# A decoder block with 32 experts: last weights loaded in halves and by output columns, bias products one expert later, three early stretches reordered

## The chip, the cores and the metric

The kernel runs on one core of one Trainium2 chip. The metric is the device time of one execution in microseconds (us); every run executes the whole program once.

## The reference, cut to what matters

One decoder layer on 256 tokens of width 1024, in float32. Three token mixers work side by side on the normalised input, a projection adds their gated sum to `x`, and a sparse expert layer adds its output:

```
h = rms_norm(x, g_mix)
u, v, q_b, k_b, v_b, q_m, gate_logits = split(h @ w_in)            # 1024 -> 6144
y_a = sgu_mixer(gelu(u), gelu(v), ...)                             # gated spatial unit
y_b = moba_attention(q_b, k_b, v_b, ...)                           # 8 heads of 64
y_c = memory_attention(q_m, rms_norm(mem, g_mem), w_mem_kv, ...)   # 4 heads of 128
x = x + (g_a * (y_a @ w_br_sgu) + g_b * (y_b @ w_br_moba) + g_c * (y_c @ w_br_mem)) @ w_out
h2 = rms_norm(x, g_ffn)
logits = h2 @ w_router + b_router                                  # top 4 of 32, softmax over these
per expert e: y = swiglu_clamped(h2[tokens of e] @ w_gate_up[e] + b_gate_up[e]) @ w_down[e] + b_down[e]
x = x + sum over the chosen experts of weight * y
```

`w_gate_up` is 32 x 1024 x 2048 and `w_down` 32 x 1024 x 1024, so the expert weights alone are 12.6 MB for each expert, 402.7 MB in all.

## The kernel before, in words

The program is written in one function, `build`, with one block of instructions for each engine (SP, GpSimd, ScalarE, TensorE, VectorE). The order on each engine is the order in which its block is written, and semaphores hold the engines together. "ScalarE" is ACT in the profile, "VectorE" DVE, "TensorE" PE, "GpSimd" POOL, and SP issues nearly all transfers on one queue.

**Front (to about 265 us).** 19 weight chunks of up to 2 MB pass through a ring of two buffers (`ring_a`). Each chunk is worked off in four steps (`chunk_part`): ScalarE rounds 128x1024 weights to float32r (`high_parts`), VectorE forms what the rounding left (`low_parts`), and TensorE multiplies three products of high and low parts (`step`, L859; 12 matmuls of 128x512). Four stage buffers hold the parts, so ScalarE can be four steps ahead of TensorE. The first chunk comes in pieces (L406 to L410), because the first product waits for the transposed input `x_raw` and for the first weights.

**Attention steps.** 24 steps (`HEAD_STEPS`) interleave 12 heads with six gate chunks, one step of gate weights for each. In step s, TensorE does what is due of `values`, `prob_transposes` and `scores`, then `step`; VectorE does `maxima(h)` and `reciprocals(h)` (the latter waits for the exponentials of that head); ScalarE does `prob_out`, `exps(h)`, `head_out`, `high_parts` and, in every fourth step, `gate_out` (L713), which copies a finished gate group out of PSUM. TensorE can start a gate group only when the group before last is copied out (`start_group`). Heads 0 and 1 begin in steps 0 and 1, heads 2 and 3 in steps 3 and 4. GpSimd multiplies each head's probabilities by the reciprocals (L547).

**Routing.** The router's logits, the four best experts of each token (`sel_done`), the ranks of the tokens (L1175 to L1179), and the one-hot matrix (L1503) that lets TensorE gather the tokens of an expert (`gather_mms`, L1009) from `h2`, the normalised rows that ScalarE writes in four copies (L752). `bias_mms` (L1023) starts the PSUM banks of gate and up with the expert's bias: four matmuls, one for each quarter.

**Experts (from about 265 us).** Each expert has 64 slots. Its weights come as three chunks of 4 MB into five pairs of buffers (`pair`, order in `ORDER`): the two halves of the gate/up matrix and the down matrix of the expert before. SP waits for `ring_free` (two counts a chunk, one for each half that TensorE has used, L462 and L473) and issues the next load into the pair that came free. The first ten 2 MB halves are loaded during the front (L455), the next ten half by half (`second_round`, L462), and from then on whole pairs (`loads_of`, L473). TensorE's order for an expert is: `up_chunks` (L1038, 32 matmuls a chunk in the profile, 16 in the program), `gather` of the next expert, `down_chunk` of the expert before (L1054), `hidden` transposes (L1046), `next_bias`. `scatter_back` (L1075) spreads the output of the expert two back over the tokens, and VectorE adds it to `x3` with the token's weight (`sum_up`, L1536). The products of the down bias (`bias_back`, L1120, two matmuls for each half of the tokens) stand in expert 0, one between its two chunks and one behind them; VectorE adds them in `sum_bias` (L1541).

**The end.** After the loop come expert 31's two up chunks, the down matrix of expert 30, and that of expert 31, whose load is cut into four parts (`LAST_PARTS`, L486). The down matrices are split by rows of the hidden dimension (`k`, the order of the `w_down_p` layout), so all 1024 output columns are finished together by the last part. Then ScalarE copies `ps_y` (`y_copy`), VectorE forms the rest (`y_low_part`), TensorE scatters both, VectorE adds 1024 columns of the first 128 tokens and twice 512 of the others (L1597), and three transfers write the output.

## Time and profile before

| what | value |
|---|---|
| runs (median of 3) | 1180.89 us (1180.8 to 1183.97) |
| profiled execution: its own time | 1182.38 us |
| profiled execution: span | 1180.7 us |
| TensorE matmuls busy | 1139.1 us (96%) |
| VectorE busy | 404.8 us (34%) |
| ScalarE busy | 242.4 us (21%) |
| GpSimd busy | 32.8 us (3%) |
| moved from and to HBM | 449.27 MB, mean 381 GB/s |
| chain that ended last | PE 68%, DMA 28%, ACT 2%, DVE 2% of the span |

The profile is taken of one execution. Its span runs from the first instruction to the last; the own time beside it also holds what lies around the span. A row of a timeline gives start, duration, engine, line, operation, output and inputs, shapes, and, in brackets, how long the engine had stood idle just before and what ended that. Each matmul of float32 operands stands as two in the profile, one in the program.

### The profile page before, as it was taken

What the parts mean: (1) busy time and instruction counts of PE and PEld (TensorE: products, weight loads), DVE (VectorE), ACT (ScalarE), POOL (GpSimd) and SP (SyncE); (2) the same over time, 40 slices, a digit from 0 to 9 for tenths busy, and PEclk for the clock granted to TensorE, in tenths of its full rate; (3) what the DMA queues carried; (4) which work ended last, traced back from release to release, by engine and by line L of the source; (5) the groups of instructions that cost most, each with busy time, mean ns of one, the idle gap of its engine ahead of it and who ended that gap; (6) DMA issues with size and microseconds to landing.
All of it is one profiled execution on the core that took longest, in us unless ns stands there. A gap on an engine that the chain in (4) does not pass through costs nothing.

```text
span 1180.7 us, 13100 instructions
## 1 busy us (share of the span) xinstructions
PE 1139.1 (96%) x5369; PEld 509.3 (43%) x5369; DVE 404.8 (34%) x618; ACT 242.4 (21%) x416; POOL 32.8 (3%) x44
## 2 busy tenths in 40 slices
PE   8999999999999999999999999999999999999996
PEld 7887788863333333333333333333333333333332
DVE  6766654742222333222222222222222222222223
ACT  6756466360000110001000000000000000000000
POOL 1001230200000000000000000000000000000000
PEclk9999999999999999999999999999999999999998
DMA  9553336898999999999999999999999999999994
GB/s 379 214 214 143 143 143 227 353 381 360 425 435 427 430 435 430 427 430 435 429 432 434 431 430 431 436 427 431 435 430 432 432 433 427 432 435 429 432 429 166
DMA packets 21230, 449.27 MB, mean 381 GB/s; under 512 B 2736, under 2 KB 2864, under 8 KB 4944
## 3 DMA queue, kind: packets, MB, share of 16 engines
q1 hardware_dynamic: 21056, 448.82, 90.0%
q8 instruction: 23, 0.38, 0.1%
q14 instruction: 7, 0.06, 0.0%
q10 hardware_dynamic: 144, 0.02, 0.0%
HBM read 447.78 MB, written 1.05 MB: 380 GB/s over the span
## 4 chain that ended last, share of the span: by engine, by line
PE 68%; DMA 28%; ACT 2%; DVE 2%; issue 1%; DVEq 0%; SPq 0%
PE psum L1038 24%; DMA ring_b<-in_w_gate_up 17%; PE psum L862 15%; PE psum L1054 14%; DMA ring_a<-in_w_gate_up 7%; PE psum L1009 4%; DMA ring_b<-in_w_down_p 3%; PE psum L1026 3%; PE psum L1075 2%; PE psum L1015 1%; PE psum L1046 1%; ACT stage_r L561 1%; PE psum L1020 1%; PE psum L840 1%; DVE stage_r L1315 1%
## 5 line engine op out<-in xcount | busy, mean ns | idle before, releaser
L1038 PE MATMUL psum<-ring_b,buffers 128*64 128x512 f32 x1632 | 365.3, 601 | 19.3 <-DMA ring_b<-in_w_gate_up 18.4
L1038 PEld LDWEIGHTS psum<-ring_b,buffers 128*64 128x64 f32 x1632 | 116.2, 138 | 251.9 <-issue 224.6
L1054 PE MATMUL psum<-ring_b,buffers 128*64 128x512 f32 x832 | 186.2, 600 | 2.1 <-DMA ring_b<-in_w_down_p 2.1
L1536 DVE SCALAR_TENSOR_TENSOR x_sb<-psum,wgt,x_sb 128x1024 f32<-128x1024 f32 x63 | 80.1, 1271 | 235.5 <-PE psum L1075 235.5
L862 PE MATMUL psum<-stage_r,model_r 128*128 128x512 f32 x576 | 139.9, 399 | 3.4 <-ACT gate_ca L621 2.0
L779 ACT ACTIVATE buffers<-buffers 128x512 f32<-128x512 f32 x32 | 20.2, 631 | 542.4 <-DVE buffers L1528 542.4
L862 PEld LDWEIGHTS psum<-stage_r,model_r 128*128 128x128 f32 x576 | 107.9, 190 | 28.1 <-issue 3.1
L1054 PEld LDWEIGHTS psum<-ring_b,buffers 128*64 128x64 f32 x832 | 58.3, 138 | 111.4 <-issue 111.4
L1315 DVE TENSOR_TENSOR stage_r<-ring_a,stage_r 128x1024 fp32r<-128x1024 f32 x72 | 90.4, 1274 | 46.0 <-ACT stage_r L561 46.0
L1545 DVE TENSOR_TENSOR y_parts<-psum,y_parts 128x512 fp32r<-128x512 f32 x32 | 22.1, 692 | 216.2 <-ACT y_parts L561 216.2
L1038 PE MATMUL psum<-ring_a,buffers 128*64 128x512 f32 x416 | 91.8, 594 | 3.5 <-DMA ring_a<-in_w_gate_up 3.5
L1528 DVE TENSOR_SCALAR buffers<-psum 128x512 f32<-128x512 f32 x32 | 22.1, 692 | 204.6 <-PE psum L1038 204.6
L561 ACT ACTIVATE stage_r<-ring_a 128x1024 fp32r<-128x1024 f32 x72 | 75.3, 1056 | 55.9 <-PE psum L862 51.3
L561 ACT ACTIVATE buffers<-psum 128x512 f32<-128x512 f32 (+1 forms) x36 | 21.2, 591 | 257.7 <-PE psum L1046 250.9
L1026 PE MATMUL psum<-bgu,expert_row 128*64 128x512 f32 x256 | 63.3, 616 | 0.0
L1009 PE MATMUL psum<-probs,gv_bc 128*64 128x512 f32 x256 | 60.5, 593 | 0.8 <-DVE gv_bc L1503 0.8
L1038 PEld LDWEIGHTS psum<-ring_a,buffers 128*64 128x64 f32 x416 | 29.4, 137 | 61.9 <-issue 56.5
L862 PE MATMUL psum<-stage_r,y_r 128*128 128x512 f32 x240 | 55.5, 391 | 0.5 <-DVE y_r L1328 0.4
L862 PEld LDWEIGHTS psum<-stage_r,y_r 128*128 128x128 f32 x240 | 44.8, 188 | 10.3 <-DVE y_r L1328 0.8
L1075 PE MATMUL psum<-y_parts,scatter 64*128 64x512 f32 x256 | 46.6, 443 | 2.2 <-DVE y_parts L1545 2.2
L1054 PE MATMUL psum<-ring_a,buffers 128*64 128x512 f32 x192 | 42.5, 595 | 0.0
L1532 DVE TENSOR_TENSOR buffers<-psum,buffers 128x512 f32<-128x512 f32 x32 | 34.4, 1074 | 1.1
(175 smaller groups left out, 634.9 us busy)
## 6 DMA issues: line engine op xcount, KB each, us to landing
ring_b<-in_w_gate_up SPq DMA_DIRECT2D x44, 4096.0 KB, 39.3
ring_b<-in_w_down_p SPq DMA_DIRECT2D x24, 4096.0 KB, 38.9
ring_a<-in_w_gate_up SPq DMA_DIRECT2D x12, 4096.0 KB, 38.8
ring_b<-in_w_gate_up SPq DMA_DIRECT2D x14, 2048.0 KB, 10.1
ring_a<-in_w_in_p SPq DMA_DIRECT2D x11, 2048.0 KB, 7.7
ring_a<-in_w_down_p SPq DMA_DIRECT2D x5, 4096.0 KB, 39.4
ring_a<-in_w_br_p SPq DMA_DIRECT2D x3, 2048.0 KB, 7.8
ring_b<-in_w_down_p SPq DMA_DIRECT2D x3, 2048.0 KB, 18.0
```

Of the source, the lines that this page charges most:

```text
L561: return nc.scalar.activation(dst, src, ACT.Copy, **kw)
L862: last = mm(bank[:, 512 * t:512 * (t + 1)], lhsT[a][:, c0 + c, t * P:(t + 1) * P], stages[i % STAGES][b][:, c, :], start=(first and c == 0 ...
L1009: last = mm(ps_x[SLOTS * half:SLOTS * (half + 1), :], onehot[:, t, 0:SLOTS], h2[:, t, 512 * half:512 * (half + 1)], start=(t == 0), stop=( ...
L1026: mm(bank[SLOTS * half:SLOTS * (half + 1), :], expert_row[:, q, :], bgu_sb, start=True, stop=False)
L1038: last = mm(bank[SLOTS * side:SLOTS * (side + 1), :], xg[:, x_chunk(kc):x_chunk(kc) + SLOTS], w[:, c, col + 512 * side:col + 512 * (side + ...
L1054: last = mm(ps_y[SLOTS * half:SLOTS * (half + 1), :], hT_sb[:, P * c + SLOTS * k:P * c + SLOTS * (k + 1)], w[:, c, 512 * half:512 * (half ...
L1075: last = mm(dst[:, 512 * half:512 * (half + 1)], scatter[r][rows_, t * P:(t + 1) * P], part_[rows_, :], start=(part_ is y_hi), stop=(part_ ...
L1315: v.tensor_tensor(lo, step_weights(i), hi.bitcast(F32), ALU.subtract).then_inc(lo_done, 1)
L1528: v.tensor_scalar(glu, ps_gate, LIMIT, None, ALU.min).then_inc(glu_done, 1)
L1532: v.tensor_tensor(by_chunks(act_h), by_rows(ps_up), by_rows(sig), ALU.mult).then_inc(h_done, 1)
L1536: v.scalar_tensor_tensor(x3[:, t, :], src, wgt[:, bass.ds(e + E * t, 1)], x3[:, t, :], ALU.mult, ALU.add).then_inc(summed, 1)
L1545: v.tensor_tensor(y_lo, ps_y, y_hi.bitcast(F32), ALU.subtract).then_inc(y_low, 1)
```

## The change

- **First loads.** The transposed input comes in three pieces instead of two (256, 256 and 512 KB), the first chunk's last 1 MB in two of 512 KB. The first step's rounding and its remainder are made in two halves of 512 columns, and TensorE starts its first six matmuls after the first.
- **First attention steps.** VectorE makes the maxima of heads 0 and 1 before it waits for the exponentials of head 0. ScalarE copies out gate group 0 ahead of head 2's exponentials instead of behind them.
- **Routing and first expert.** The quarters 0 and 1 of expert 0's bias stay ahead of the ranks; 2 and 3 go behind the token transposes. GpSimd makes the last of the four pieces of `h2` (`h2_last`). `bias_back` and `sum_bias` move from expert 0 to expert 1.
- **End.** Expert 31's second up chunk comes in halves, expert 30's down matrix in parts of 2, 1 and 1 MB, each with a wait of its own on TensorE. Expert 31's down matrix has a layout by output columns (`w_down_l`): the first 2 MB hold output columns 0 to 255 and 512 to 767, the second the others, in five parts. Matmuls on it have 256 columns (`last_down`); each half is copied, split, scattered and added by itself (`last_scatter`), and the output goes out in four transfers. The hidden transposes of expert 31 go between the halves of expert 30's down matrix, into the buffer `xn`.

On TensorE, around the start of expert 0 (`bgu,expert_row` are the bias products, `sel` the ranks, `probs,gv_bc` the gather, `xn` the token transposes, `ring` the up chunks, `v_bdown,gv_bc` the down bias products). Before:

```order
L1026 MATMUL psum<-bgu,expert_row 64x512 x4
L1175 MATMUL psum<-sel,before_b 128x32
L1176 MATMUL psum<-sel,ones_b 128x32
L1177 MATMUL psum<-sel,before_b 128x32
L1178 MATMUL psum<-sel,ones_b 128x32
L1179 MATMUL psum<-sel,ones_b 128x32
L1009 MATMUL psum<-probs,gv_bc 64x512 x4
L1020 MATMUL psum<-ident,gv_bc 128x128 x2
L1185 MATMUL psum<-ident,wgt 32x128 x2
L1015 MATMUL psum<-ident,xn 128x128 x4
L1038 MATMUL psum<-ring_b,buffers 64x512 x16
L1120 MATMUL psum<-v_bdown,gv_bc 128x512 x2
```

The same place of the changed kernel:

```order
L1069 MATMUL psum<-bgu,expert_row 64x512 x2
L1218 MATMUL psum<-sel,before_b 128x32
L1219 MATMUL psum<-sel,ones_b 128x32
L1220 MATMUL psum<-sel,before_b 128x32
L1221 MATMUL psum<-sel,ones_b 128x32
L1222 MATMUL psum<-sel,ones_b 128x32
L1052 MATMUL psum<-probs,gv_bc 64x512 x4
L1063 MATMUL psum<-ident,gv_bc 128x128 x2
L1228 MATMUL psum<-ident,wgt 32x128 x2
L1058 MATMUL psum<-ident,xn 128x128 x4
L1069 MATMUL psum<-bgu,expert_row 64x512 x2
L1081 MATMUL psum<-ring_b,buffers 64x512 x32
```

Two bias products have moved from ahead of the ranks to behind the token transposes, and both up chunks now follow each other without the down bias products.

On ScalarE, in the attention steps 1 to 4 (`probs,ss<-probs,ss` are the exponentials of a head, `stage_r` the rounded weights, `gate_ca` the gate group's copy, `probs<-psum` the transposed probabilities). Before:

```order
L685 ACTIVATE probs,ss<-probs,ss 128x256
L561 ACTIVATE stage_r<-ring_a 128x1024 x2
L561 ACTIVATE probs<-psum 128x384
L685 ACTIVATE probs,ss<-probs,ss 128x128
L685 ACTIVATE probs,ss<-probs,ss 128x256
L561 ACTIVATE stage_r<-ring_a 128x1024
L621 ACTIVATE gate_ca<-psum,rstd 128x512 x2
```

The same place of the changed kernel:

```order
L719 ACTIVATE probs,ss<-probs,ss 128x256
L591 ACTIVATE stage_r<-ring_a 128x1024 x2
L591 ACTIVATE probs<-psum 128x384
L591 ACTIVATE stage_r<-ring_a 128x1024
L655 ACTIVATE gate_ca<-psum,rstd 128x512 x2
L719 ACTIVATE probs,ss<-probs,ss 128x128
L719 ACTIVATE probs,ss<-probs,ss 128x256
```

The gate group's copy, with the rounding that goes with it, has moved ahead of head 2's exponentials.

On TensorE, at the end, from expert 31's second up chunk (`ring_b,buffers 64x512` are up and down products, `ident,buffers` the hidden transposes, `y_parts,scatter` the scatter). Before:

```order
L1038 MATMUL psum<-ring_b,buffers 64x512 x16
L1075 MATMUL psum<-y_parts,scatter 128x512 x4
L1054 MATMUL psum<-ring_b,buffers 64x512 x16
L1046 MATMUL psum<-ident,buffers 128x128 x4
L1075 MATMUL psum<-y_parts,scatter 128x512 x4
L1054 MATMUL psum<-ring_b,buffers 64x512 x8
L1075 MATMUL psum<-y_parts,scatter 128x512 x4
L1054 MATMUL psum<-ring_b,buffers 64x512 x8
L1075 MATMUL psum<-y_parts,scatter 128x512 x8
```

The same place of the changed kernel:

```order
L1081 MATMUL psum<-ring_b,buffers 64x512 x16
L1118 MATMUL psum<-y_parts,scatter 128x512 x4
L1097 MATMUL psum<-ring_b,buffers 64x512 x8
L1089 MATMUL psum<-ident,buffers 128x128 x4
L1097 MATMUL psum<-ring_b,buffers 64x512 x8
L1287 MATMUL psum<-ring_b,xn 64x256 x16
L1118 MATMUL psum<-y_parts,scatter 128x512 x8
L1287 MATMUL psum<-ring_b,xn 64x256 x8
L1300 MATMUL psum<-y_last,scatter 128x256 x8
L1287 MATMUL psum<-ring_b,xn 64x256 x8
L1300 MATMUL psum<-y_last,scatter 128x256 x8
```

The last down matrix is now 32 matmuls of 256 columns in place of 16 of 512, with expert 30's scatters and the first half's scatter between them.

The diff, cut to its core:

```diff
@@ SP
-            sp.dma_start(x_raw[:, 0:4, :], x_t[:, 0:4, :]).then_inc(xt_in[0], 16)
-            sp.dma_start(first[:, 0:2, :], front[0][0][:, 0:2, :]).then_inc(first_in, 16)
-            sp.dma_start(first[:, 2:4, :], front[0][0][:, 2:4, :]).then_inc(second_in, 16)
-            sp.dma_start(x_raw[:, 4:8, :], x_t[:, 4:8, :]).then_inc(xt_in[1], 16)
-            sp.dma_start(first[:, 4:8, :], front[0][0][:, 4:8, :]).then_inc(ring_full[0], 16)
+            sp.dma_start(x_raw[:, 0:2, :], x_t[:, 0:2, :]).then_inc(xt_in[0], 16)
+            sp.dma_start(first[:, 0:2, :], w_first[:, 0:2, :]).then_inc(step_in[0], 16)
+            sp.dma_start(x_raw[:, 2:4, :], x_t[:, 2:4, :]).then_inc(xt_in[1], 16)
+            sp.dma_start(first[:, 2:4, :], w_first[:, 2:4, :]).then_inc(step_in[1], 16)
+            sp.dma_start(x_raw[:, 4:8, :], x_t[:, 4:8, :]).then_inc(xt_in[2], 16)
+            sp.dma_start(first[:, 4:6, :], w_first[:, 4:6, :]).then_inc(step_in[2], 16)
+            sp.dma_start(first[:, 6:8, :], w_first[:, 6:8, :]).then_inc(ring_full[0], 16)
...
-            loads_of(TURNS, 1)
-            last_chunk = PER_EXPERT * E - 1
-            sp.wait_ge(ring_free, 2 * (last_chunk - PAIRS + 1))
+            sp.wait_ge(ring_free, 2 * (chunk_at(E - 1, 0) - PAIRS + 1))
+            sp.dma_start(pair(chunk_buffer(chunk_at(1, 0))), up_src(E - 1, 0)).then_inc(pair_full[chunk_buffer(chunk_at(1, 0))], 16)
+            for half in range(2):
+                a = slice(CHUNK * half, CHUNK * (half + 1))
+                sp.wait_ge(ring_free, 2 * (chunk_at(E - 1, 1) - PAIRS) + half + 1)
+                sp.dma_start(pair(chunk_buffer(chunk_at(1, 1)))[:, a], up_src(E - 1, 1)[:, a]).then_inc(up_tail[half], 16)
...
+            for n, (q, c0, c1) in enumerate(LAST_PARTS):
+                a = slice(CHUNK * q + 512 * c0, CHUNK * q + 512 * c1)
+                sp.wait_ge(ring_free, 2 * (LAST_CHUNK - PAIRS) + q + 1)
+                sp.dma_start(pair(chunk_buffer(LAST_CHUNK))[:, a], w_down_l[:, a]).then_inc(last_full[n], 16)
@@ GpSimd, at the end of its block
+            pool.wait_ge(x_rstd, 1)
+            nc.gpsimd.tensor_scalar(by_chunks(h2[:, 1, 512:1024]), by_rows(x3[:, 1, 512:1024]),
+                                    rstd[:, SS_X2SUM + 1:SS_X2SUM + 2], None, ALU.mult).then_inc(h2_last, 1)
@@ ScalarE
+                if s == 3:
+                    gate_out(0)
                 for h in head_at(s):
                     exps(h)
...
-                if s % 4 == 3:
+                if s % 4 == 3 and s > 3:
                     gate_out(s // 4)
@@ TensorE
-            bias_mms()
+            bias_mms((0, 1))
...
             token_transposes().then_inc(xt_done, 1)
-            up_chunks(0, 0, lambda: bias_back(0))
-            bias_back(1)
+            bias_mms((2, 3))
+            up_chunks(0, 0, None)
             gather(1)
...
-                    up_chunks(turn, r, None)
-                    gather(e + 1)
+                    up_chunks(turn, r, lambda: bias_back(0))
+                    gather(e + 1, lambda: bias_back(1))
...
+            def last_down(q, c0, c1):
+                w = pair(chunk_buffer(LAST_CHUNK))[:, CHUNK * q:CHUNK * (q + 1)].rearrange("p (c s n) -> p c s n", c=KC, s=2)
+                for kc in range(c0, c1):
+                    k, c = divmod(kc, 4)
+                    for side in range(2):
+                        last = mm(ps_last[q][SLOTS * side:SLOTS * (side + 1), :],
+                                  hT_last[:, P * c + SLOTS * k:P * c + SLOTS * (k + 1)], w[:, kc, side, :],
+                                  start=(kc == 0), stop=(kc == KC - 1))
...
+            def last_scatter(q):
+                pe.wait_ge(y_low, E + q)
+                for t in range(NT):
+                    pe.wait_ge(summed, NT * E - 1 + q + t * q)
...
+            for n, (q, c0, c1) in enumerate(LAST_PARTS):
+                pe.wait_ge(last_full[n], 16)
+                last_down(q, c0, c1)
+                if n == 1:
+                    scatter_back(E - 2, 0, (E - 2) % TURN)
+                    scatter_mms(1, (E - 2) % TURN, last_sum).then_inc(scattered, 1)
+                if n == 2:
+                    pe.wait_ge(st_out, E)
+                    last_scatter(0)
+            last_scatter(1)
@@ VectorE
+                if s == 0:
+                    maxima(0)
+                    maxima(1)
+                    reciprocals(0)
+                elif s == 1:
+                    reciprocals(1)
```

## Rows read from the trace of the kernel before

**Rows 1.** The chain in order of time, experts: start us, us, what.

```profile
695.53 39.95 DMA ring_b<-in_w_gate_up
...
753.14 40.68 DMA ring_a<-in_w_gate_up
```

**Rows 2.** Timelines of DVE and PE at the start.

```profile
7.32 1.23 DVE L1315 TENSOR_TENSOR stage_r<-ring_a,stage_r 128x1024 fp32r<-128x1024 f32 x1 [0.39 <-ACT stage_r L561]
...
8.69 22.07 PE L862 MATMUL psum<-stage_r,model_r 128*128 128x512 f32 x96 [1.38 <-DVE stage_r L1315]
```

**Rows 3.** Timelines of PE and ACT, attention steps 0 to 4.

```profile
111.17 0.93 PE L909 MATMUL psum<-attn_sb 64*128 64x128 f32 x8 [1.23 <-ACT probs L685]
...
112.03 3.02 PE L862 MATMUL psum<-stage_r,model_r 128*128 128x512 f32 x12
...
119.16 4.61 PE L862 MATMUL psum<-stage_r,model_r 128*128 128x512 f32 x12 [2.00 <-ACT gate_ca L621]
...
123.71 0.87 PE L942 MATMUL psum<-probs,attn_sb 128*64 128x256 f32 x8
...
110.14 0.40 ACT L685 ACTIVATE probs<-probs,ss 128x128 f32<-128x128 f32 x1 [2.83 <-DVE ss L1378]
```

**Rows 4.** The chain in order of time, just ahead of 119.16 us.

```profile
116.03 0.99 ACT probs L685 x4
```

**Rows 5.** Stretches: us, busy of PE, PEld, DVE, ACT, POOL, then PEclk, DMA share, GB/s.

```profile
119.40:122.80 3.40, 3.40 (x9) 2.63 (x9) 2.28 (x9) 1.08 (x5) 0.72 (x2) 0.51 0.71 198
...
1153.70:1157.00 3.30, 3.30 (x8) 1.09 (x10) 1.44 (x2) 0.00 (x0) 0.00 (x0) 0.50 0.97 402
```

**Rows 6.** Timelines of PE, DVE and ACT, routing and expert 0.

```profile
256.66 3.27 PE L1026 MATMUL psum<-bgu,expert_row 128*64 128x512 f32 x8
...
260.96 1.94 PE L1009 MATMUL psum<-probs,gv_bc 128*64 128x512 f32 x8 [0.82 <-DVE gv_bc L1503]
...
272.12 1.98 PE L1120 MATMUL psum<-v_bdown,gv_bc 32*128 32x512 f32 x4
...
258.20 0.23 DVE L1491 TENSOR_TENSOR sel<-wsT 128x64 bf16<-128x64 f32 x1
...
255.81 4.02 ACT L561 ACTIVATE probs<-x_sb,rstd 128x512 f32<-128x512 f32 x4 [0.23 <-DVE rstd L1462]
```

**Rows 7.** GpSimd by line and shape: count, busy us, mean ns, idle before.

```profile
L547 POOL TENSOR_SCALAR probs<-probs,rstd 128x256 f32<-128x256 f32 x16 | 17.4, 1091 | 11.3 <-DVE rstd L1383 11.3
```

**Rows 8.** SP issue; then size and time to landing of the issues at 321.73 and 292.02.

```profile
321.73 0.33 SPq L473 DMA_DIRECT2D ring_b<-in_w_down_p  x1
...
ring_b<-in_w_down_p SPq DMA_DIRECT2D x1, 4096.0 KB, 13.1
...
ring_a<-in_w_down_p SPq DMA_DIRECT2D x1, 2048.0 KB, 7.3
```

**Rows 9.** Timelines of PE and SP at the end; landing of the last two parts.

```profile
1143.79 7.09 PE L1038 MATMUL psum<-ring_b,buffers 128*64 128x512 f32 x32 [1.72 <-DMA ring_b<-in_w_gate_up]
...
1153.62 8.78 PE L1054 MATMUL psum<-ring_b,buffers 128*64 128x512 f32 x32 [2.08 <-DMA ring_b<-in_w_down_p]
...
1163.81 0.73 PE L1075 MATMUL psum<-y_parts,scatter 64*128 64x512 f32 x4 [0.83 <-DVE y_parts L1545]
...
1168.72 3.65 PE L1054 MATMUL psum<-ring_b,buffers 128*64 128x512 f32 x16
...
1121.77 1.75 SPq L486 DMA_DIRECT2D ring_b<-in_w_down_p  x4
...
ring_b<-in_w_down_p SPq DMA_DIRECT2D x2, 512.0 KB, 39.9
```

**Rows 10.** Costliest groups of the page (mean ns), and the last DVE row.

```profile
L1536 DVE SCALAR_TENSOR_TENSOR x_sb<-psum,wgt,x_sb 128x1024 f32<-128x1024 f32 x63 | 80.1, 1271 | 235.5 <-PE psum L1075 235.5
...
L1545 DVE TENSOR_TENSOR y_parts<-psum,y_parts 128x512 fp32r<-128x512 f32 x32 | 22.1, 692 | 216.2 <-ACT y_parts L561 216.2
...
1175.77 1.40 DVE L1597 SCALAR_TENSOR_TENSOR x_sb<-psum,wgt,x_sb 128x512 f32<-128x512 f32 x2
```

175 lines of the change are left out of this document (114 added, 61 removed).

## The prediction, made before the changed kernel ran

> **What bounds the kernel now.** I read the chain in order of time first, then the timelines where it changes hands. In the experts the chain runs along loads [rows 1]: two that end it end 58.34 us apart (753.14 + 40.68 against 695.53 + 39.95), two experts later, so an expert takes 29.17 us for 12.6 MB, 431 GB/s. TensorE is faster: it stands idle for 1.72 us before expert 31's second up chunk until a load has landed [rows 9]. So the reader is to see a stream of loads that sets the pace, and the question is from which load on it never stops. That is the load issued at 321.73 us [rows 8]. Its 4 MB landed after 13.1 us; 2 MB issued into an idle queue took 7.3, and 2 MB more at the stream's pace take 29.17 / 6 = 4.86, so alone it would have taken 12.2. It stood 0.9 us behind others, and from here on TensorE frees buffers faster than they are filled. Before it, TensorE's order sets when buffers come free, so the chain there is TensorE's.
>
> Two stretches therefore count. Whatever lets TensorE free that buffer sooner moves the whole stream. And the last byte lands near 1163.3 us: the last two of four parts issued from 1121.77 take 39.9 us in the median [rows 9]; the span ends at 1180.7, 17.4 us later. In between nothing can be won.
>
> **First loads.** VectorE's first remainder runs from 7.32 to 8.55, 1.23 us, and TensorE starts at 8.69 [rows 2]. In two halves ScalarE and VectorE each have half as much ahead of the first matmul; ScalarE's operation is of about the same length. So the start moves by between 0.6 (half of VectorE's) and 1.2 (half of both). I take 0.9, as the smaller transfers ahead also land a little sooner. Below the 0.6 lies 0.3, if the later pieces of weights hold the next steps. Two more issues on SP push its later ones back by under 1 us, and these wait in the queue anyway.
>
> **First attention steps.** TensorE stands idle twice: 1.23 us at 111.17 for head 1's exponentials, and 2.00 us at 119.16 for the copy of gate group 0 [rows 3]. Head 1's exponentials were held for 2.83 us by VectorE [rows 3], which made head 1's maxima only after head 0's exponentials; with both maxima first they can run some 2.8 us sooner, and the first wait goes. The gate's copy stood behind head 2's exponentials, which began at 116.03 [rows 4], about 1 us after the gate's last step had ended (112.03 + 3.02 = 115.05). Ahead of them it starts when that step ends and is done while TensorE does the spatial products. That is 3.2 us of idle time. After the second wait the granted clock was 0.51 for 3.4 us [rows 5], the 1.2 GHz level, and the 12 matmuls of a step took 4.61 instead of 3.02 us [rows 3]: 1.6 more. I take 4.8 us in all. Head 2's exponentials now come behind the copy; late next would be the scores of head 4. They need head 3's exponentials, which follow the copy, head 2's exponentials and VectorE's maxima and are there near 121; TensorE reaches those scores two steps after 116, near 123. Bounds: 3.2 without the clock (and under that the rival below), 5.2 with the shorter gaps that hide behind the two waits.
>
> **Routing and the first experts.** The eight bias matmuls took 3.27 us and ended at 259.93, with the ranks behind them, though the selection was there at 258.43 [rows 6]. Half of them end near 258.3, ahead of it, so the one-hot matrix and the gather at 260.96, which waited for it [rows 6], move 1.3 us up. The gather also needs all four pieces of `h2`. ScalarE's four copies ended at 259.83 (255.81 + 4.02) [rows 6]; three end at 258.8. The fourth is GpSimd's: its 128x256 product takes 1.09 us [rows 7], so 128x512 some 2.2, done at 258.0, 1.5 us before the gather. The other half of the bias fits behind the token transposes, where TensorE waited about as long for the scaled tokens. The down bias products, 1.98 us twice [rows 6], leave expert 0 and come back in expert 1, ahead of the buffer that counts: they free the buffers of the first experts up to 5 us sooner, which fills holes in the stream ahead of 321.73, but the load of 321.73 itself gets only the 1.3 us. With it goes the 0.9 us that this load stood behind others, since these are now through sooner: 2.2 us. Bounds: 0.9 (the gather gets nothing) and 4 (if the stream were set by the earlier loads). I take 2.2, the row nearest to it being that load.
>
> Against GpSimd's piece stands a rule. The Trainium skill ("GPSIMD Engine Reference", Specifications) says that GpSimd shares its SBUF interfaces with VectorE and contends with VectorE instructions that read two SBUF inputs. No row shows such an instruction beside a product of GpSimd. Were the piece to take twice as long, it would end at 260.2 and hold the gather, due at 259.7, by 0.5 us.
>
> **The end.** I count in the times of the old trace; a shift of the stream moves all of them. The stream's pace gives 4.86 us for 2 MB, so with the last byte at 1163.3 the pieces land at 1138.9 and 1143.7 (second up chunk), 1148.7, 1151.2, 1153.6 (down matrix of 30), 1156.0, 1158.4, 1160.9, 1162.1 and 1163.3 (of 31). TensorE is free for the second up chunk at 1143.79 - 1.72 = 1142.07 [rows 9] and never waits for a load again: up chunk 7.0 to 1149.1, scatter 0.7, half a down matrix 3.5 (half of 7.09), transposes 0.6, half 3.5 to 1157.4, two parts of the last matrix 3.5 to 1160.9, expert 30's two scatters 1.4 to 1162.2, the next part 1.8 to 1164.0. Here VectorE is late: two sums of 1.27 [rows 10] and a remainder of 256 columns, half of 0.69, hold the first half's scatter until 1164.6. Scatter 0.7 and the last two parts 1.8 end at 1167.1. Then half a remainder (0.35) and before it ScalarE's copy, about as long (0.3), a scatter (0.7) and two sums of 512 columns, 0.70 each [rows 10], the first beside the scatter: 1169.5. From the last sum to the end of the span it was 1180.7 - 1177.2 = 3.5 us [rows 10]: 1173.0. The old tail lost 1.72 and 2.08 us to two loads, 1.7 to the half clock after the second (8.78 for 7.09, 0.50 granted [rows 5, 9]), 0.83 to the remainder, and did the last copy, remainder, scatter and sums at full width. By these steps the gain is 7.6.
>
> What the trace does not show is a down product of 256 columns. 64 of them in the profile (32 in the program) take 7.0 us if they cost by columns: 16 of 512 took 3.65 us [rows 9], 228 ns each. At worst one of 256 costs as much as one of 512: 7 us more, all of it on TensorE's path but the 0.6 it waits for VectorE. The nearest row is the attention's products on 64 weight columns, half of them with 256 columns and half with 128: eight took 0.87 us [rows 3], against 0.68 by columns, 1.28 times; by that the 64 take 2.0 us more. Part of that row is the pipeline's fill, which a longer row of products pays once, so I take 0.6 more and a gain of 7.0. Below, nothing speaks for a gain beyond columns.
>
> The Trainium skill ("TensorE: Matmul & The Clock Gate", The mechanism) speaks against this: weight loads overlap matmuls in flight only where the row group differs. By it each of the 64 would pay its load, by that page's formula ("LDWEIGHTS") an estimated 53 ns for 64 columns, 3.4 us in all. The row of 0.87 us leaves 0.19 us for eight, 24 ns for each at most, so I don't follow it.
>
> **Sum.** 0.9 + 4.8 + 2.2 + 7.0 = 14.9 us. The profiled execution took 1182.38 us and would take 1167.5; it stands 1.5 us over the median of the runs, 1180.89, from which the sum gives **1166.0 us**.
>
> **Rivals.**
> 1. The products of 256 columns cost well over their columns, or the half clock falls into the tail, where TensorE no longer waits and each such stretch costs 1.7 us: 3 to 5 us less, 1169 to 1171. For it: the row of 0.87 us, and that the clock fell after gaps of 2 us [rows 3, 5, 9]; against: no such gap is left behind 1142. By the Trainium skill's rule on weight loads the time would be 1168.8. Chance 0.17.
> 2. The attention wait moves: head 2's exponentials, now behind the copy, hold heads 3 and 4, TensorE idles there and the clock falls again; 3 to 4 of the 4.8 us come back: 1169 to 1170. For it: the order on ScalarE; against: in the stretch of rows 5 ScalarE is busy for 1.08 and VectorE for 2.28 of 3.40 us. Chance 0.08.
> 3. The stream does not follow: the loads ahead of 321.73 are not through sooner, and term three is 0.9, or GpSimd's piece takes some of it: 1167.3 to 1168.0. Chance 0.1, inside the range.
> 4. Slower than before: the clock stays at the lower level through the tail. From 1142 to 1167 TensorE works without a wait, 25 us; at 1.2 GHz these double, a loss of 25 us against a gain of 14.9: 1191. It decides from some 15 us at half clock on. Against it: rows 5 show a stretch of 3.3 us there, behind an idle gap that goes. Chance 0.02.
> 5. The parts do nothing at the end, as the loads were issued 40 us ahead and TensorE, not the last load, set the end: then only 7.9 us are left, 1173.0. Against it: the two waits for loads in rows 9. Chance 0.03.
>
> **How the numbers follow.** The forecast keeps 0.60. The terms' lower bounds (0.3, 3.2, 0.9, and 0.9 for the end) leave 5.3 us, 1175.6; the upper ones (1.2, 5.2, 4, 7.6) give 18 us, 1162.9. They will not all miss on one side. The worst price of the narrow products alone gives 1172.1, so the range goes to 1172, and to 1162 on the other side; it holds the forecast and rivals 1 to 3. 0.3% is 3.5 us, about what a measurement of this kernel can tell from no change. Faster by more: every case but the fourth, less some slip of several terms at once, 0.95; within: 0.03; slower: 0.02.
>
> **What would show it.** Right: the first matmul near 7.8; no idle gap over 1 us and no half clock on TensorE around attention steps 3 and 4; the step after them 4.8 + 0.9 us sooner; the first up chunk 7 us sooner; the 4 MB load of 321.73 issued near 314.7; the last byte near 1155.4; no wait for loads behind the second up chunk's start; 10.3 us from the last byte to the end. Wrong: matmuls of 256 columns above 115 ns apart, a gather that waits for GpSimd, or a new gap on TensorE between 110 and 135 us.

## The result, and the profile of the changed kernel

The changed kernel takes 1172.53 us (median of 4 runs, 1171.53 to 1174.06) against 1181.31 us (4 runs, 1180.8 to 1183.97) of the kernel before beside it: a ratio of 0.9922, interval 0.9903 to 0.9942, 8.8 us. Its profiled execution took 1173.23 us with a span of 1171.4, 9.15 and 9.3 us less than before. The forecast was 1166.0 (1162 to 1172): the sign is right, 8.8 us came instead of 14.9, and the time lies 0.5 us outside the range.

**Start.** Timelines of TensorE and ScalarE; these answer to [rows 2].

```profile
7.17 2.98 PE L905 MATMUL psum<-stage_r,model_r 128*128 128x512 f32 x12 [0.64 <-DVE stage_r L1397]
11.58 8.40 PE L905 MATMUL psum<-stage_r,model_r 128*128 128x512 f32 x36 [1.42 <-DVE stage_r L1402]
20.17 11.18 PE L905 MATMUL psum<-stage_r,model_r 128*128 128x512 f32 x48 [0.19 <-DVE stage_r L1402]
...
9.12 1.06 ACT L591 ACTIVATE stage_r<-ring_a 128x1024 fp32r<-128x1024 f32 x1 [0.92 <-DMA ring_a<-in_w_in_p]
```

TensorE starts 1.52 us sooner, and the same 96 matmuls end at 20.17 + 11.18 = 31.35 instead of 8.69 + 22.07 = 30.76: 0.59 us later. The second step's weights reach ScalarE only at 9.12, and TensorE waits 1.42 us.

**Attention.** TensorE, answering to [rows 3].

```profile
110.52 0.93 PE L952 MATMUL psum<-attn_sb 64*128 64x128 f32 x8
...
116.69 3.02 PE L905 MATMUL psum<-stage_r,model_r 128*128 128x512 f32 x12 [0.19 <-ACT gate_ca L655]
119.64 0.87 PE L985 MATMUL psum<-probs,attn_sb 128*64 128x256 f32 x8
```

Both waits are gone, the step takes 3.02 us again, and the last row stands 4.07 us sooner than before (123.71): 4.66 us won here, 0.59 lost at the start.

**Routing.** Timelines of TensorE, VectorE, ScalarE and GpSimd, answering to [rows 6]; then the stretch at the lower clock (columns as in [rows 5]).

```profile
252.85 1.08 PE L1069 MATMUL psum<-bgu,expert_row 128*64 128x512 f32 x4 [0.42 <-DVE expert_row L1562]
254.97 0.18 PE L1218 MATMUL psum<-sel,before_b 128*128 128x32 bf16 x1 [1.04 <-DVE sel L1585]
...
256.09 3.68 PE L1052 MATMUL psum<-probs,gv_bc 128*64 128x512 f32 x8 [0.82 <-DVE gv_bc L1597]
...
262.36 13.95 PE L1081 MATMUL psum<-ring_b,buffers 128*64 128x512 f32 x64
...
252.02 0.69 DVE L1562 TENSOR_SCALAR expert_row<-part,turn 128x256 f32<-128x256 f32 x1
...
253.58 0.53 DVE L1581 COPY rep<-top 128x8 f32<-128x8 f32 x1
...
251.81 3.16 ACT L591 ACTIVATE probs<-x_sb,rstd 128x512 f32<-128x512 f32 x3 [0.23 <-DVE rstd L1556]
...
251.88 2.21 POOL L584 TENSOR_SCALAR probs<-x_sb,rstd 128x512 f32<-128x512 f32 x1 [35.04 <-DVE rstd L1556]
```

```profile
254.40:261.20 6.80, 5.41 (x20) 2.39 (x21) 2.22 (x12) 3.72 (x7) 0.00 (x0) 0.50 1.01 429
```

ScalarE's copies start 4.00 us sooner than before (251.81 against 255.81), and the gather starts 0.87 us nearer to them. But it runs at the 1.2 GHz level for 3.68 instead of 1.94 us, and from its start to the first up chunk it is 6.27 us instead of 4.14. The first up chunk starts at 262.36, before at 265.10: 2.74 us sooner where 7.0 were forecast.

**The load that the forecast rested on**, and the last byte: SP's timeline; then size and time to landing of the issue at 318.81 and of the last of the five, at 1129.53. They answer to [rows 8, 9].

```profile
318.81 0.33 SPq L489 DMA_DIRECT2D ring_b<-in_w_down_p  x1
...
1115.60 18.17 SPq L510 DMA_DIRECT2D ring_b<-in_w_down_l  x5
```

```profile
ring_b<-in_w_down_p SPq DMA_DIRECT2D x1, 4096.0 KB, 14.4
...
ring_b<-in_w_down_l SPq DMA_DIRECT2D x1, 512.0 KB, 31.5
```

The issue is 2.92 us sooner than before, not 7.0; the load takes 14.4 instead of 13.1 us; the last byte lands at 1161.0, 2.4 us sooner, not 7.9.

**End.** Timelines of TensorE, and of VectorE for the last sums, answering to [rows 9, 10].

```profile
1111.90 7.09 PE L1081 MATMUL psum<-ring_b,buffers 128*64 128x512 f32 x32 [1.75 <-DMA ring_b<-in_w_gate_up]
...
1139.26 7.09 PE L1081 MATMUL psum<-ring_b,buffers 128*64 128x512 f32 x32
...
1154.59 3.62 PE L1287 MATMUL psum<-ring_b,xn 128*64 128x256 f32 x32
1158.15 1.20 PE L1118 MATMUL psum<-y_parts,scatter 64*128 64x512 f32 x8
1159.28 1.95 PE L1287 MATMUL psum<-ring_b,xn 128*64 128x256 f32 x16
1161.83 0.74 PE L1300 MATMUL psum<-y_last,scatter 64*128 64x256 f32 x8 [0.61 <-issue]
1162.50 1.95 PE L1287 MATMUL psum<-ring_b,xn 128*64 128x256 f32 x16
1165.39 0.73 PE L1300 MATMUL psum<-y_last,scatter 64*128 64x256 f32 x8 [0.94 <-DVE y_last L1689]
...
1165.94 1.41 DVE L1694 SCALAR_TENSOR_TENSOR x_sb<-psum,wgt,x_sb 128x512 f32<-128x512 f32 x2 [0.60 <-PE psum L1300]
```

No load is waited for from expert 31's second up chunk on, and 32 products of 256 columns take 3.62 us, 113 ns each: half of the 228 of 512 columns. The last byte is 10.4 us from the end of the span (1171.4), before 17.3. The last load that TensorE waits for is the one of 1111.90, which is expert 30's second up chunk.

### The profile page after: what moved, and what is told of

It is laid out like the page before. It is cut to its first block, busy times and chain, and to the rows that moved or that the text cites. A ratio compares the mean times of both kernels' runs of the same rounds, so it can differ in the third digit from the quotient of the medians.

```text
span 1171.4 us, 13194 instructions
## 1 busy us (share of the span) xinstructions
PE 1136.4 (97%) x5409; PEld 509.3 (43%) x5409; DVE 405.3 (35%) x621; ACT 241.9 (21%) x417; POOL 36.1 (3%) x45
## 4 chain that ended last, share of the span: by engine, by line
PE 68%; DMA 28%; DVE 1%; ACT 1%; issue 0%; SPq 0%; DVEq 0%
PE psum L1081 24%; DMA ring_b<-in_w_gate_up 24%; PE psum L905 15%; PE psum L1097 14%; PE psum L1052 4%; DMA ring_a<-in_w_gate_up 3%; PE psum L1069 2%; PE psum L1118 2%; PE psum L1058 1%; DMA ring_a<-in_w_in_p 1%; PE psum L1089 1%; PE psum L1063 1%; PE psum L1287 1%; PE psum L878 1%; ACT stage_r L591 1%
## 5 line engine op out<-in xcount | busy, mean ns | idle before, releaser
L1081 PE MATMUL psum<-ring_b,buffers 128*64 128x512 f32 x1632 | 363.4, 598 | 15.2 <-DMA ring_b<-in_w_gate_up 15.1
L1081 PEld LDWEIGHTS psum<-ring_b,buffers 128*64 128x64 f32 x1632 | 115.9, 138 | 246.9 <-issue 223.7
L1097 PE MATMUL psum<-ring_b,buffers 128*64 128x512 f32 x800 | 177.4, 595 | 0.0
L1097 PEld LDWEIGHTS psum<-ring_b,buffers 128*64 128x64 f32 x800 | 55.1, 137 | 103.9 <-issue 103.9
L591 ACT ACTIVATE stage_r<-ring_a 128x1024 fp32r<-128x1024 f32 (+1 forms) x73 | 75.5, 1044 | 54.8 <-PE psum L905 49.9
L905 PEld LDWEIGHTS psum<-stage_r,y_r 128*128 128x128 f32 x240 | 44.8, 188 | 10.4 <-DVE y_r L1415 0.8
L1052 PEld LDWEIGHTS psum<-probs,gv_bc 128*64 128x64 f32 x256 | 18.7, 139 | 37.5 <-issue 37.5
## 6 DMA issues: line engine op xcount, KB each, us to landing
ring_b<-in_w_gate_up SPq DMA_DIRECT2D x16, 2048.0 KB, 10.7
```

Of the source, the lines that this page charges most:

```text
L591: return nc.scalar.activation(dst, src, ACT.Copy, **kw)
L905: last = mm(bank[:, 512 * t:512 * (t + 1)], lhsT[a][:, c0 + c, t * P:(t + 1) * P], stages[i % STAGES][b][:, c, :], start=(first and c == 0 ...
L1052: last = mm(ps_x[SLOTS * half:SLOTS * (half + 1), :], onehot[:, t, 0:SLOTS], h2[:, t, 512 * half:512 * (half + 1)], start=(t == 0), stop=( ...
L1081: last = mm(bank[SLOTS * side:SLOTS * (side + 1), :], xg[:, x_chunk(kc):x_chunk(kc) + SLOTS], w[:, c, col + 512 * side:col + 512 * (side + ...
L1097: last = mm(ps_y[SLOTS * half:SLOTS * (half + 1), :], hT_sb[:, P * c + SLOTS * k:P * c + SLOTS * (k + 1)], w[:, c, 512 * half:512 * (half ...
```

## The experiments

Every kernel is the changed kernel with one edit, if nothing else is said. The table puts the profiles side by side. "Front": first transposes of `gate_ca` on TensorE. "1/rms": VectorE's reciprocal ahead of `h2`; behind it the distance from there to the first up chunk, and how long the granted clock stood at 0.5 around the routing. "4 MB": issue of the load that is at 321.73 in [rows 8]; then the distance from it to the last byte, and from the last byte to the end of the span. Each profile is of one execution, and in several it is the slowest or the fastest of its runs. All in us; the time is the median of 4 to 8 runs, the ratio is to the kernel before beside it.

| kernel | time | ratio, interval | front | 1/rms | to up chunk | low clock | 4 MB | to last byte | to end |
|---|---|---|---|---|---|---|---|---|---|
| before | 1181.31 | | 30.60 | 255.61 | 9.49 | 3.4 | 321.73 | 841.7 | 17.3 |
| changed | 1172.53 | 0.9903-0.9942 | 31.18 | 251.61 | 10.75 | 6.8 | 318.81 | 842.2 | 10.4 |
| e4_end_only | 1175.32 | 0.9936-0.9969 | 30.63 | 254.09 | 9.69 | 3.4 | 320.41 | 842.2 | 10.4 |
| e8_attn_back | 1176.92 | 0.9948-0.9974 | 31.19 | 256.23 | 10.34 | 6.8 | 323.02 | 842.3 | 10.0 |
| e1_loads_whole | 1171.86 | 0.9904-0.9935 | 30.96 | 251.37 | 9.85 | 3.4 | 317.62 | 842.0 | 10.4 |
| e9_x_whole | 1171.79 | 0.9898-0.9928 | 30.45 | 250.80 | 9.74 | 3.4 | 316.93 | 844.0 | 10.7 |
| e2_h2_scalar | 1172.60 | 0.9910-0.9943 | 31.12 | 251.56 | 9.85 | 6.8 | 317.87 | 842.5 | 11.7 |
| e3_bias_ahead | 1171.73 | 0.9901-0.9935 | 31.36 | 251.75 | 11.95 | 10.2 | 320.15 | 841.9 | 10.0 |
| e10_routing_before | 1172.13 | 0.9911-0.9937 | 31.11 | 251.49 | 8.95 | 0 | 316.89 | 841.9 | 10.0 |
| e12_bias_in_waits | 1173.27 | 0.9915-0.9941 | 31.15 | 251.44 | 10.01 | 3.4 | 317.91 | 843.5 | 12.3 |
| e14_fill_waits | 1172.44 | 0.9910-0.9937 | 31.15 | 251.48 | 9.18 | 0 | 317.12 | 841.8 | 11.7 |
| e7_down_bias | 1172.85 | 0.9906-0.9934 | 31.47 | 251.83 | 10.97 | 10.2 | 319.37 | 841.9 | 10.3 |
| e6_bias_later | 1175.33 | 0.9924-0.9957 | 31.01 | 251.31 | 10.97 | 10.2 | 323.08 | 841.8 | 10.2 |
| e11_scatter_later | 1171.73 | 0.9906-0.9931 | 31.14 | 251.49 | 9.97 | 6.8 | 317.91 | 841.8 | 10.0 |
| e13_together | 1171.66 | 0.9910-0.9935 | 30.38 | 250.69 | 8.95 | 0 | 316.10 | 841.8 | 9.6 |
| e15_together_filled | 1173.17 | 0.9907-0.9934 | 30.33 | 250.69 | 11.01 | 6.8 | 318.15 | 844.3 | 11.9 |

### The end and the attention steps alone

**e4_end_only**: the kernel before with the end of the changed kernel.

> The kernel before with the end of the changed kernel alone (loads in halves and parts, last down matrix by columns, output in four transfers). My theory: the end gains 6.9 us by itself, so the time is 1174.4 us (1173.8 to 1175.0) against 1181.3 of the kernel before, with the last byte landing near 1163.4 us as before and 10.4 us from it to the end of the span. Rival: part of the gain at the end came from the earlier stream (a larger lead of TensorE over the loads), so it is 4 to 6 us here and TensorE waits for a load in the tail: 1175.3 to 1177.3.

Measured: 1175.32 us, 6.15 less than the 1181.47 beside it (interval of the ratio 3.7 to 7.6 us), and 10.4 us from the last byte to the end. The median lies 0.3 us over the theory's range, at the near edge of the rival's; against the rival, the profile has no wait for a load behind expert 30's second up chunk. In this profile the old attention code has the same wait of 2.00 us as [rows 3] and no low clock behind it:

```profile
119.16 3.06 PE L887 MATMUL psum<-stage_r,model_r 128*128 128x512 f32 x12 [2.00 <-ACT gate_ca L644]
```

**e8_attn_back**:

```diff
-                if s == 3:
-                    gate_out(0)
                 for h in head_at(s):
                     exps(h)
...
-                if s == 0:
-                    maxima(0)
-                    maxima(1)
-                    reciprocals(0)
-                elif s == 1:
-                    reciprocals(1)
-                else:
-                    for h in head_at(s):
-                        maxima(h)
-                        reciprocals(h)
+                for h in head_at(s):
+                    maxima(h)
+                    reciprocals(h)
```

> The changed kernel with the attention steps 0 to 3 in the order of before (maxima and exponentials of head 1, copy of gate group 0). My theory: 3.2 us of waiting come back on TensorE near 111 and 119 us, with or without 1.6 us of a lower clock behind them, and all of it reaches the first load of the experts: 3.2 to 4.8 us there and 2.5 to 4.8 us in the time, 1175.0 to 1177.3. Rival: the stream takes part of it, as it stands behind itself from the first experts on; then 1 to 2 us: 1173.5 to 1174.5.

Measured: 1176.92 us, 4.4 over the changed kernel; the 4 MB load 4.2 us later. The stream passes it on. Here the step behind the wait took 4.33 us (4.61 in [rows 3], 3.06 in e4): behind the same wait of 2.00 us the lower clock came in two of these three executions.

### The first loads

**e1_loads_whole**:

```diff
-            sp.dma_start(x_raw[:, 0:2, :], x_t[:, 0:2, :]).then_inc(xt_in[0], 16)
+            sp.dma_start(x_raw[:, 0:4, :], x_t[:, 0:4, :]).then_inc(xt_in[0], 16)
             sp.dma_start(first[:, 0:2, :], w_first[:, 0:2, :]).then_inc(step_in[0], 16)
-            sp.dma_start(x_raw[:, 2:4, :], x_t[:, 2:4, :]).then_inc(xt_in[1], 16)
...
-            sp.dma_start(first[:, 4:6, :], w_first[:, 4:6, :]).then_inc(step_in[2], 16)
-            sp.dma_start(first[:, 6:8, :], w_first[:, 6:8, :]).then_inc(ring_full[0], 16)
+            sp.dma_start(first[:, 4:8, :], w_first[:, 4:8, :]).then_inc(ring_full[0], 16)
```

> The changed kernel with the first transfers whole again (transposed input 512 and 512 KB, first chunk 512, 512 and 1024 KB); the first step stays in two halves. My theory: the smaller pieces, not the halved step, made the front late, because a piece of 256 KB takes as long to land as one of 512 KB and so puts the second step's weights back from 7.85 to 9.09 us. Then here these weights land near 7.9, the first matmul starts near 7.7 us, TensorE does not wait 1.42 us before the second step, the first transposes of gate_ca start at 29.5 to 29.9 us (31.18 changed kernel, 30.60 before), and the time is 1171.2 us if nothing else moves (1170.5 to 1172.0). Rival: the halved step itself gains nothing, since its second half and the second step wait for VectorE anyway; then these transposes start at 30.6 or later and the time stays at 1172.5.

**e9_x_whole**: the same, with the first chunk's last two pieces kept.

> The changed kernel with the transposed input in two transfers of 512 KB as before, the first chunk in four of 512 KB, the first step in two halves. My theory: the third step's weights, which came in one piece of 1 MB, hold TensorE once the first product starts sooner (0.79 us in the run with whole pieces), and the input in pieces of 256 KB holds the second step's (1.42 us). With neither, TensorE starts near 7.6 us and waits for nothing over 0.3 us until the first transposes of gate_ca, which start at 29.6 to 30.0 us (31.18 changed kernel, 30.96 with whole pieces); the time is 1171.3 us (1170.6 to 1172.0). Rival: the transfers are late by their number, not by the input's pieces; the second step waits 1 us or more, the transposes start at 30.6 or later, and the time stays at 1172.5.

TensorE in e1_loads_whole, then in e9_x_whole:

```profile
7.59 6.13 PE L903 MATMUL psum<-stage_r,model_r 128*128 128x512 f32 x24
14.52 16.60 PE L903 MATMUL psum<-stage_r,model_r 128*128 128x512 f32 x72 [0.79 <-DVE stage_r L1400]
```

```profile
7.62 11.39 PE L904 MATMUL psum<-stage_r,model_r 128*128 128x512 f32 x48
19.43 11.18 PE L904 MATMUL psum<-stage_r,model_r 128*128 128x512 f32 x48 [0.41 <-DVE stage_r L1401]
```

Both start 1.1 us sooner than before and give most or all of it back: e1 at the third step, whose weights come in the piece of 1 MB, e9 at the fifth, which needs the next chunk. The first transposes of `gate_ca` start at 30.96 and 30.45 (before 30.60, changed 31.18), so both theories missed their number (29.5 to 30.0). What is shown: with the input in pieces of 256 KB these transposes start at 31.01 to 31.47 in ten profiles, with the input whole and the first chunk in four at 30.38, 30.33 and 30.45 (e13, e15, e9), so the pieces cost about 0.7 us. Against the 30.60 and 30.63 of the old start, the start in halves then wins 0.15 to 0.3 us and no more, because the weights behind it set the pace. The times, 0.7 us below the changed kernel, fit, but their intervals overlap with its own.

### The routing

**e2_h2_scalar**:

```diff
-            pool.wait_ge(x_rstd, 1)
-            nc.gpsimd.tensor_scalar(by_chunks(h2[:, 1, 512:1024]), by_rows(x3[:, 1, 512:1024]),
-                                    rstd[:, SS_X2SUM + 1:SS_X2SUM + 2], None, ALU.mult).then_inc(h2_last, 1)
...
-                for half in range(2 - t):
+                for half in range(2):
```

> The changed kernel with the fourth piece of h2 back on ScalarE; GpSimd does nothing at the routing. My theory: GpSimd's piece slowed two VectorE operations beside it (0.69 for 0.35 us, 0.53 for 0.17 us) and put the selection 0.4 to 0.7 us back, while the gather gains nothing from it, as ScalarE's fourth copy would end about 4.2 us after the reciprocal and the gather starts 4.3 us after it. Here the two take 0.35 and 0.17 us, the ranks start 0.3 to 0.7 us sooner after the reciprocal, the gather at the same distance within 0.3 us, and the time is 1172.5 within 0.8. Rival: the gather needs the fourth piece; it starts 0.5 us or more later and the time is 1173.0 to 1174.

VectorE and TensorE of e2_h2_scalar:

```profile
251.97 0.35 DVE L1557 TENSOR_SCALAR expert_row<-part,turn 128x256 f32<-128x256 f32 x1
...
253.49 0.17 DVE L1576 COPY rep<-top 128x8 f32<-128x8 f32 x1
...
255.84 3.37 PE L1048 MATMUL psum<-probs,gv_bc 128*64 128x512 f32 x8 [1.01 <-ACT probs L587]
```

As expected: without GpSimd's piece the two operations take 0.35 and 0.17 us instead of 0.69 and 0.53, and the gather, now waiting for ScalarE's fourth copy, starts 4.28 us behind the reciprocal instead of 4.48. `expert_row` takes 0.69 us in all ten profiles with the piece and 0.35 in all six without. The copy is held until GpSimd's product ends: in the changed kernel that is 251.88 + 2.21 = 254.09, and the copy ends at 253.58 + 0.53 = 254.11. So it is, within 0.03 us, in all eight profiles where the copy starts over 0.2 us ahead of that end; in e6 and e7, where it starts at that end, it takes 0.17. The selection stands behind this copy, so it waits for the piece: the ranks start 3.36 us behind the reciprocal in the changed kernel and 2.96 here. The piece wins nothing; the time, 1172.6, does not change.

**e3_bias_ahead** and **e12_bias_in_waits** (four bias products ahead of the ranks; three ahead and one behind them):

```diff
-            bias_mms((0, 1))
+            bias_mms()
...
-            bias_mms((2, 3))
```

> The changed kernel with all four bias products of expert 0 ahead of the ranks again. My theory: the two products that went away left TensorE idle for 1.04 us ahead of the ranks and 0.82 us behind them, and the clock fell for 6.8 us instead of 3.4, so that the gather ran at the lower level (3.68 for 1.94 us). Here the stretch at about half clock is 3.4 us, the gather takes 1.9 to 2.8 us, the first up chunk starts 0.5 to 1.5 us sooner after the reciprocal than the 10.6 us of the changed kernel, and the time is 1171.5 us (1170.8 to 1172.5). Rival: the clock falls in any case; four products at the lower level take 3.3 us, the ranks start later than the selection by over 0.5 us, the gather is at half clock too, and the up chunk starts 11 us or more after the reciprocal: 1173 to 1174.

> The changed kernel with three of the four bias products ahead of the ranks and one between the ranks and the gather, none behind the token transposes. My theory: TensorE's waits of 1.04 and 0.82 us around the ranks lengthen the stretch at the lower clock; with work in them it is at most 3.6 us in most executions, the ranks start within 0.3 us of the changed kernel's distance, the first up chunk starts 8.6 to 9.6 us after the reciprocal instead of 10.75, and the time is 1171.5 us (1170.8 to 1172.3). Rival: the clock falls in the router's small products already, whatever stands behind them; the products at the lower level put the ranks back by 0.3 to 0.8 us, the up chunk starts 10 us or more after the reciprocal, and the time is 1172.5 to 1173.2.

Both theories fell in the profiles. In e3 the clock was low for 10.2 us though TensorE had work ahead of the ranks, the gather took 3.68 us, and the up chunk started 11.95 us behind the reciprocal; yet the median of its runs, of which the profiled one is the second slowest, is 0.8 us below the changed kernel. In e12 three products at the lower level took 3.59 us and put the ranks 4.76 us behind the reciprocal (3.36): its rival's course, and the slowest median of the four routing variants (e2, e3, e10, e12).

**e10_routing_before**: e2 and e3 together.

> The changed kernel with both changes at the routing undone: all four pieces of h2 on ScalarE, all four bias products ahead of the ranks (the down bias products stay in expert 1). My theory: the reordered routing starts the first up chunk 9.7 to 11.0 us after the reciprocal in six profiles, 10.4 in the mean, the old one 9.5 and 9.7 us in two, so it loses 0.8 us instead of gaining 1.3. Here the up chunk starts 9.4 to 9.9 us after the reciprocal, the 4 MB load is issued 0.5 to 1.2 us sooner than 318.81 us, and the time is 1171.7 us (1171.0 to 1172.4). Rival: the low clock stretch is as long in either order (7 us or more), then the up chunk starts 10.5 us or more after the reciprocal and the time is 1172.5 to 1173.5.

Its profile has no low clock at the routing at all. The same four bias products (eight rows of the profile) took 3.27 us in [rows 6]. First the stretch of the kernel before in which they ran (columns as in [rows 5]), then TensorE and VectorE here:

```profile
256.00:259.40 3.40, 3.40 (x12) 1.36 (x11) 2.12 (x13) 3.40 (x4) 0.00 (x0) 0.50 1.00 419
```

```profile
252.40 1.94 PE L1065 MATMUL psum<-bgu,expert_row 128*64 128x512 f32 x8
...
253.79 0.22 DVE L1578 TENSOR_TENSOR sel<-wsT 128x64 bf16<-128x64 f32 x1
...
254.26 0.19 PE L1214 MATMUL psum<-sel,before_b 128*128 128x32 bf16 x1
...
255.78 1.94 PE L1048 MATMUL psum<-probs,gv_bc 128*64 128x512 f32 x8 [1.22 <-ACT probs L587]
```

At the full clock all four bias products end at 254.34, 0.33 us behind the selection (254.01), the ranks start 0.25 us behind it, and the gather waits for ScalarE's fourth copy anyway: nothing has to move away. The 4 MB load is 1.92 us sooner than in the changed kernel, the profiled execution took 1170.66 us, but the median is 1172.13 and the runs reach 1173.4.

**e14_fill_waits**: products that nobody reads in the two waits (`fillers`, two ahead of the ranks, one ahead of the gather).

```diff
+            fillers(2)
             pe.wait_ge(masks_done, 2)
             pe.wait_ge(sel_done, 1)
```

> The changed kernel with three products that nobody reads on TensorE (each like a bias product of 64x512, into a bank that is not yet in use): two in the wait ahead of the ranks, one in the wait between the ranks and the gather. Theory (waits lengthen the stretch at the lower clock): with the waits filled it is 3.6 us or less, as in the profiles with the old order, against 3.6 to 10.4 in the seven profiles of the changed order (6.9 in the mean); the gather takes 1.9 to 2.6 us and the first up chunk starts 9.3 to 9.9 us after the reciprocal; the time is 1171.8 us (1171.0 to 1172.6). Rival (the router's small products already decide the clock): the stretch is 6.8 us or longer, the products at the lower level hold the ranks by 0.5 us or more, the up chunk starts 10.5 us or more after the reciprocal, and the time is 1173 to 1174.5.

TensorE, and the stretch around it:

```profile
252.73 1.08 PE L1069 MATMUL psum<-bgu,expert_row 128*64 128x512 f32 x4 [0.42 <-DVE expert_row L1568]
253.61 1.88 PE L1074 MATMUL psum<-bgu,expert_row 128*64 128x512 f32 x4
```

```profile
248.20:260.60 12.40, 11.88 (x72) 6.70 (x71) 6.58 (x28) 8.43 (x14) 2.12 (x1) 1.00 0.98 396
```

No low clock, a gather of 1.93 us, the up chunk at 9.18 although the fillers held the ranks by 0.58 us: as the theory of the waits has it. The time, 1172.44, is not told apart from the changed kernel. And see e15.

### The stream

**e7_down_bias** puts `bias_back` and `sum_bias` back into expert 0; **e6_bias_later** moves them behind expert 0's down matrix:

```diff
-                    up_chunks(turn, r, lambda: bias_back(0))
-                    gather(e + 1, lambda: bias_back(1))
+                    up_chunks(turn, r, None)
+                    gather(e + 1)
...
                 down_chunk(turn, r)
+                if isinstance(e, int) and e == 1:
+                    bias_back(0)
                 hidden(e)
+                if isinstance(e, int) and e == 1:
+                    bias_back(1)
```

> The changed kernel with the down bias products back in expert 0 (and their sums on VectorE). My theory: their move filled the hole of the stream near 292 us, but the load of 4 MB near 319 us does not move, as TensorE does the same work ahead of it; only its wait behind others grows. So here the loads near 285 us are issued 3.5 to 4 us later, a hole of 2 to 3 us stands ahead of them, the 4 MB load is issued at the same time within 0.5 us and lands 12.5 to 13.2 us later without a hole; the time is 1172.5 within 0.8. Rival: the first experts' loads set the stream, so that the hole is added to everything behind it: 1174.5 to 1175.5.

> The changed kernel with the two down bias products of expert 1 moved behind expert 0's down matrix. My theory: the load of 4 MB that landed at 333.22 us came 12.24 us behind the one before because TensorE freed its buffer only 2.2 us before that one landed, with the 3.9 us of down bias products just ahead of it. Here this load is issued near 314.9 us (318.81), lands 9.7 to 10.4 us behind the one before (330.7 to 331.4), and up to 2.5 us reach the last byte unless a later load becomes late instead: 1170.0 to 1171.5. Rival: the hole has nothing to do with when the load is issued (another use of the transfer engines, code loading near 315 us); it stays at 12 us and the time at 1172.5.

SP in e7_down_bias; then TensorE in e6_bias_later:

```profile
289.67 3.76 SPq L478 DMA_DIRECT2D ring_a<-in_w_down_p  x2
296.53 13.85 SPq L478 DMA_DIRECT2D ring_b<-in_w_gate_up  x4
319.37 0.33 SPq L489 DMA_DIRECT2D ring_b<-in_w_down_p  x1
```

```profile
305.68 1.98 PE L1163 MATMUL psum<-v_bdown,gv_bc 32*128 32x512 f32 x4
307.59 0.66 PE L1089 MATMUL psum<-ident,buffers 128*128 128x128 f32 x4
308.98 3.55 PE L1163 MATMUL psum<-v_bdown,gv_bc 32*128 32x512 f32 x4 [0.73 <-DVE x_sb L1639]
312.46 3.68 PE L1069 MATMUL psum<-bgu,expert_row 128*64 128x512 f32 x8
```

e7 came nearly as expected: the loads of 285.53 are issued 4.14 us later (289.67), the 4 MB load 0.56 us, of which 0.44 are there at the first up chunk already (251.83 + 10.97 = 262.80, changed 262.36), and the time, 1172.85, is the same. No gain of the down bias's move is shown. In e6 my theory fell: I had the wrong buffer. The 4 MB load goes where expert 2's first up chunk comes free, so it could not be issued sooner; instead there was a new wait of 0.73 us for VectorE's sum, 6.8 us at the lower clock followed it, the issue came 4.27 us later than in the changed kernel, and the last byte 3.9. That shows by accident how closely the end follows this one issue.

How long this load then takes does not matter. Size and time to landing of it in e14 and in e1:

```profile
ring_b<-in_w_down_p SPq DMA_DIRECT2D x1, 4096.0 KB, 12.2
...
ring_b<-in_w_down_p SPq DMA_DIRECT2D x1, 4096.0 KB, 14.7
```

The last byte is 841.8 us from the issue in the one and 842.0 in the other.

### Loose ends together

**e11_scatter_later**:

```diff
-                if n == 2:
+                if n == 3:
                     pe.wait_ge(st_out, E)
                     last_scatter(0)
```

> The changed kernel with the first half's scatter of the last down matrix one part later on TensorE (behind the fourth of the five parts). My theory: TensorE waited 0.61 us for VectorE there, with work at hand, so this wait goes and the last byte to the end of the span takes 9.7 to 9.9 us instead of 10.4; the time is 1171.9 us (1171.3 to 1172.5). Rival: the last byte's part then comes out just as late, because the fourth part has not landed when TensorE gets there; no change at the end, 1172.5.

The wait of 0.61 us is gone and the end is 10.0 us from the last byte, 0.4 less (9.7 to 9.9 expected); the time is 1171.73 us.

**e13_together** (e9, e10 and e11 in one) and **e15_together_filled** (with a filler ahead of the gather and one ahead of the up chunk):

> The changed kernel with the input in two transfers and the first chunk in four, both changes at the routing undone, and the first half's scatter one part later. My theory: 0.7 us at the start, 0.8 at the routing, 0.6 at the end, less what the stream takes: 1170.5 us (1169.7 to 1171.3), with the 4 MB load issued near 317.0 us and the last byte some 842 us behind that issue. Rival: the stream's first loads are bound by their own transfers from the first buffer on, so that an earlier issue of the 4 MB load is not passed on and only the end's 0.6 us shows: 1171.9.

> The kernel of e13_together with two products that nobody reads: one between the ranks and the gather, one ahead of the first up chunk, where TensorE waits for the last piece of h2 and for the scaled tokens. Theory (waits lengthen the low stretch): no execution then has more than 3.6 us of it at the routing, so the slow ones among the six runs of e13_together (1173.48 and 1174.04 us) do not recur and the median is 1170.6 us (1169.8 to 1171.3). Rival (the small products decide): the low stretch comes as often as before, the extra products cost up to 0.5 us each where it does, and the median is 1171.7 to 1172.7.

e13's profiled execution is the fastest of all, 1169.35 us, with the 4 MB load at 316.10, sooner than the 317.0 summed up; but its six runs reach 1174.04, and the median of 1171.66 misses the expected range and is (ratio 0.9923) not told apart from the changed kernel's 0.9922. e15 ended the theory of the waits as the only cause: with fillers, the clock fell during the router's small products and stayed low to 257.5 (first fence, a stretch), and the profiled execution lost again at the end (second fence, TensorE):

```profile
250.60:257.40 6.80, 6.80 (x25) 2.95 (x26) 3.72 (x21) 5.91 (x8) 0.00 (x0) 0.51 1.01 427
```

```profile
1113.32 8.78 PE L1080 MATMUL psum<-ring_b,buffers 128*64 128x512 f32 x32 [1.73 <-DMA ring_b<-in_w_gate_up]
```

No version here is shown to beat the changed kernel.

## Why the prediction was partly wrong, by its own steps

- **What bounds the kernel: right.** From the issue of the 4 MB load to the last byte it is 841.7 to 842.5 us in 13 of the 16 profiles, however the front was changed; in the other three (e9, e12, e15: 843.5 to 844.3) the load behind it landed 11.2 to 11.4 us after it, where the 13 have 9.7. So the miss is in how far this issue moved: 2.92 instead of 7.0 us, and in 1.4 us more between it and the last byte.
- **First loads, 0.9: wrong, -0.6 us.** The failed step is "I take 0.9, as the smaller transfers ahead also land a little sooner". The first weights land sooner and the second ones later: the first step's at 5.63 instead of 6.21 us, the second step's at 9.09 instead of 7.85. The old front had too little slack in steps two to five to take that, or an earlier start, up (e1, e9). The lower bound named the cause, later pieces that hold the next steps, but put it at 0.3 instead of below nothing.
- **First attention steps, 4.8: right in size**, 4.66 in the profile and 4.4 in the time of e8. The 1.6 us of clock in it are no fixed price: e4 has the wait without them. That they were there in the profile before and in e8's is the luck of these executions.
- **Routing, 1.3 of the third term: wrong, -1.3 at the up chunk.** The failed step is "Half of them end near 258.3, ahead of it, so the one-hot matrix and the gather ... move 1.3 us up". It costs the products by a row of 3.27 us that was itself taken at the 1.2 GHz level; at the full clock all eight take 1.94 and hold next to nothing (e10). The gather came 0.87 us nearer and not 1.3, because the selection waited for GpSimd's piece (0.4 us, e2); and from the gather to the up chunk it took 2.13 us more, 1.74 of them the gather itself, in 6.8 instead of 3.4 us at the lower clock. At like low clock the changed order is 9.74 and 9.85 us (e9, e1) where the old one is 9.49 and 9.69: no gain. The Trainium skill ("GPSIMD Engine Reference", Specifications) lists two kinds of VectorE instruction that contend with GpSimd, those with two SBUF inputs and those in a two-port performance mode; I weighed the first alone. The slowed ones are a copy and a scalar operation with one tensor input each, so if the rule bears here, it is by its other half; no row shows the mode they ran in. The Trainium skill ("SBUF — State Buffer", SBUF: two separate sides) adds that the one that starts first holds the shared ports for its whole instruction and the other waits. The copy agrees, as it ends with GpSimd's product in eight profiles. The scalar operation does not: it started 0.14 us behind a product of 2.21 us and lost 0.34.
- **"With it goes the 0.9 us that this load stood behind others": wrong.** The load took 14.4 us, though it was issued only 2.2 us before the one ahead had landed (12.2 alone, by the prediction). And no shorter time would have been passed on: the load took 12.2 to 14.7 us in those 13 profiles, and the last byte does not follow it. By these profiles the term is worth nothing; only the issue counts. e7, with the hole back, has the same distance (841.9).
- **The end, 7.0: right**, 6.9 in the profile and 6.15 in e4's time. Products of 256 columns cost by columns: the row that allows 24 ns for each weight load, not the 53 ns estimate, was the one to follow. (64 of them at half of 228 ns are 7.3 us, not the 7.0 of the prediction; the rows show 3.62 + 1.95 + 1.95.) Left out was the wait of 1.75 us at 1111.90: in four profiles (e2, e12, e14, e15) the clock fell behind it, that chunk took 8.78 us, and the end came 11.7 to 12.3 us behind the last byte. In the kernel before, two waits for loads stood between this place and the end [rows 9] and could have hidden such a loss; that was not tried. So the half of rival 1 on the clock does occur, in some executions, from a gap ahead of the tail.
- **Sum in the profile:** -0.6 + 4.66 - 1.26 + 0.1 = 2.9 at the 4 MB load, -0.5 on the way to the last byte, 6.9 at the end: 9.3. Rival 3 named two of the failures, GpSimd's piece and loads that are not through sooner, but priced them at 1.3 to 2.0 us; with the lower clock they came to 4.0 (2.6 at the up chunk, 1.4 behind the issue).

**Open:** what decides the clock at the routing. The seven profiles with the changed order and GpSimd's piece have 3.4 to 10.2 us at the lower level, the four with the old order 0 to 3.4, and filling the waits removed it once (e14); but e3, with the wait ahead of the ranks filled, and e15, with both filled, had long stretches, both starting in the small products ahead. The Trainium skill ("TensorE: Matmul & The Clock Gate", What's actually happening) says that what watches the activity for the gate runs freely and does not start anew with a kernel, so that the same program meets it at other places from run to run; the same wait of 2.00 us with and without a low clock [rows 3, and e4] agrees. Runs of one kernel spread by 1.5 to 5.5 us here, and one profile is one draw of it. So the losses at the first loads and at the routing are shown in the profiles; in the medians of e1, e2, e9, e10 and e13, which undo them, no difference from the changed kernel is shown.

## What to carry to other kernels

Before a duration from a row goes into a sum, look at the granted clock over that row: a product timed at the lower level may owe its price to the clock and not to its place, and then there is little to win by moving it. An earlier first operation is worth only the slack of the operations behind it, so follow the next four or five, each with its own transfer. Find the one issue from which the stream never stops, and price every edit ahead of it by how far it moves that issue alone.

## What the runs showed of the hardware that was not expected

- A wait of 0.73 us on TensorE was followed by 6.8 us at the 1.2 GHz level, and the next load was issued 4.27 us later (e6); a wait of 2.00 us passed without it in e4.
- VectorE's copy of 128x8 beside GpSimd's product of 128x512 ended with that product, within 0.03 us, in eight of eight profiles in which it began well before that end.
- Halving a transfer to 256 KB did not halve its time: in the changed kernel's profile the second piece of the input landed 1.6 us behind the transfer ahead of it (0.8 to 1.6 in the ten profiles with pieces), the pieces of 512 KB around it 1.2 to 1.8 us behind theirs.
- Matmuls on 64 weight columns that alternate between the two halves of the output's partitions take 0.24 us each (eight in 1.94); on the same half 0.47 (e14, four in 1.88), at the same granted clock. The four also write the same place of one bank each time, which was not tried apart.
- Two loads of the changed kernel landed 6.5 and 6.4 us behind the one ahead instead of 4.9, at 289.8 and 316.1 us; while each was on its way, a packet of instructions was on the transfer engines too (row: queues from 314 to 316 us). That it is the cause was not tried, and packets at 341.7 and 369.0 us came beside loads that landed 9.7 us behind the one ahead, as 4 MB do elsewhere.

```profile
q8 instruction: 1, 0.02, 3.4%
```
